# Eight attention heads set between projection parts and output-weight parts

**Trace summary.** The page is one execution under the profiler, slowest core; times in us unless marked ns, Lnnn a source line. Parts: engine busy times, 40 slices in busy tenths (PEclk is TensorE's granted clock), DMA queues, the critical chain, the costliest instruction groups (busy, mean ns, idle before and its releaser), DMA issues.

```text
span 1335.7 us, 20473 instructions
## 1 busy us (share of the span) xinstructions
PE 1265.2 (95%) x7055; PEld 1091.0 (82%) x7055; DVE 1027.1 (77%) x1269; ACT 868.9 (65%) x1074; POOL 67.0 (5%) x73
## 2 busy tenths in 40 slices
PE   2879999999998799999999999999999999999995
PEld 2868888888897588898898898898898898898894
DVE  7965555555545757798998988989989989989994
ACT  7725544444544534777778768768768778778783
POOL 3724000000000001000000000000000000000000
PEclk8899999999999699999999999999999999999998
DMA  7159965554380022999999999999999999999950
GB/s 128 33 109 326 372 202 186 192 183 134 121 302 4 3 94 68 375 387 348 339 370 337 344 368 340 340 375 340 334 380 337 333 379 326 344 376 331 344 217 34
DMA packets 129132, 349.05 MB, mean 261 GB/s; under 512 B 23088, under 2 KB 56048, under 8 KB 117616
## 3 DMA queue, kind: packets, MB, share of 16 engines
q1 hardware_dynamic: 129072, 348.27, 73.4%
HBM read 343.25 MB, written 2.62 MB: 259 GB/s over the span
## 4 chain that ended last, share of the span: by engine, by line
PE 89%; DVE 6%; ACT 2%; SPq 2%; issue 1%; DMA 0%; DVEq 0%; ACTq 0%
PE ps L1846 26%; PE ps L1848 26%; PE ps L1847 26%; PE ps L1676 4%; PE ps L2086 2%; SPq L452 2%; PE ps L1726 1%; PE ps L2127 1%; PE ps L2128 1%; PE ps L1741 1%; DVE xn L1309 1%; PE ps L1763 1%; ACT xn L727 0%; ACT uT L727 0%; DVE sc L1422 0%
## 5 line engine op out<-in xcount | busy, mean ns | idle before, releaser
L444 DVE TENSOR_TENSOR lo<-raw,hi 128x1024 fp32r<-128x1024 f32 (+1 forms) x668 | 754.4, 1170 | 208.3 <-ACT hi L438 192.1
L438 ACT ACTIVATE hi<-raw 128x1024 fp32r<-128x1024 f32 (+1 forms) x674 | 674.2, 1019 | 307.7 <-PE ps L1848 306.8
L1846 PE MATMUL ps<-hi,xeT_hi 128*128 128x512 f32 (+1 forms) x768 | 288.0, 375 | 0.0
L1848 PE MATMUL ps<-hi,xeT_lo 128*128 128x512 f32 (+1 forms) x768 | 285.1, 371 | 0.0
L1847 PE MATMUL ps<-lo,xeT_hi 128*128 128x512 f32 (+1 forms) x768 | 284.9, 371 | 0.0
L1846 PEld LDWEIGHTS ps<-hi,xeT_hi 128*128 128x128 f32 x768 | 144.5, 188 | 19.8 <-issue 0.2
L1848 PEld LDWEIGHTS ps<-hi,xeT_lo 128*128 128x128 f32 x768 | 144.2, 188 | 20.1
L1847 PEld LDWEIGHTS ps<-lo,xeT_hi 128*128 128x128 f32 x768 | 144.3, 188 | 19.7
L1846 PE MATMUL ps<-hi,turned_hi 128*128 128x512 f32 x352 | 137.0, 389 | 2.7 <-issue 2.7
L1848 PE MATMUL ps<-hi,turned_lo 128*128 128x512 f32 x352 | 137.3, 390 | 0.0
L1847 PE MATMUL ps<-lo,turned_hi 128*128 128x512 f32 x352 | 137.1, 389 | 0.0
(11 more groups left out here) (298 smaller groups left out, 1365.0 us busy)
## 6 DMA issues: line engine op xcount, KB each, us to landing
raw<-in_moe_w_gate_up_dram SPq DMA_DIRECT2D x256, 512.0 KB, 6.0
raw<-in_moe_w_down_dram SPq DMA_DIRECT2D x88, 1024.0 KB, 6.6
raw<-in_moe_w_gate_up_dram SPq DMA_DIRECT2D x128, 384.0 KB, 3.9
raw<-in_ffn_w_gate_up_dram SPq DMA_DIRECT2D x44, 512.0 KB, 5.6
raw<-in_attn_w_qkv_dram SPq DMA_DIRECT2D x24, 512.0 KB, 4.6
raw<-in_ffn_w_down_dram SPq DMA_DIRECT2D x22, 512.0 KB, 4.5
raw<-in_ssm_w_glu_dram SPq DMA_DIRECT2D x16, 512.0 KB, 6.2
raw<-in_attn_w_o_dram SPq DMA_DIRECT2D x8, 512.0 KB, 11.3
```

The source lines that it names most:

```text
L438: nc.scalar.activation(hi[at.slot(p)][:, 0:at.width(p)], raw[r][:, cols], ACT.Copy).then_inc(hi_ready, 1)
L444: dve.tensor_tensor(lo[at.slot(p)][:, 0:at.width(p)], raw[r][:, cols], hi[at.slot(p)][:, 0:at.width(p)].bitcast(F32), ALU.subtract).then_i ...
L1846: mm(o, left[0], right[0], start=first, stop=False)
L1848: return mm(o, left[1], right[0], start=False, stop=last)
```

**Timings so far.**

| what | us |
|---|---|
| measured, median of 3 | 1339.81 |
| the profiled execution's own time | 1337.39 |
| its span in the profile | 1335.7 |
| TensorE busy | 1265.2 (95%) |
| VectorE busy | 1027.1 (77%) |
| ScalarE busy | 868.9 (65%) |

**Task.**

```python
q, k, v = jnp.split(h @ w_qkv, 3, axis=-1)             # 1024 x 3072; 8 heads x 2 maps x 64
s = jnp.einsum('bhmqd,bhmkd->bhmqk', qb, k).astype(f32) * scale
s = s + bias_table[:, rel_bucket(rel)][None, :, None]
s = jnp.where((rel >= 0)[None, None, None], s, -jnp.inf)
p = jax.nn.softmax(s, axis=-1)
p = p[:, :, 0] - lam * p[:, :, 1]
o = jnp.einsum('bhqk,bhkd->bhqd', p.astype(v.dtype), v)
o = rms_norm(o, subln_g) * (1.0 - lambda_init)         # over the 128 features of a head
return o @ w_o                                         # 1024 x 1024, added to x
```

**Modification.** The projections go v (first half), q and k of heads 0 to 3, q and k of heads 4 to 7, v (second half): the order is 4, 0, 2, 1, 3, 5. Blocks of q and k are loaded so that a part holds 256 output columns of four row chunks, and two heads are complete after two parts. The scores, turns and sums of heads 0 to 3, and the scores of head 4, are set between the last twelve projection parts, on each engine at its place. For heads 4 to 7 the scores run two heads ahead; the output weights go by halves of the input features, so that the four parts for heads 0 to 3 can be used after those heads alone, two of them after the sums of head 5 and two after head 6. Root, scaling and turn are done in two halves of four heads. The scores, probabilities and turned probabilities move to parts of other buffers (v, kT, bias, gain), so that the next norm's gain is loaded after the last turn is copied. Scores, turns and sums have one PSUM buffer each. In the diff, longer runs of removed lines are left out; they stand in the kernel above.

```diff
@@ -95,6 +95,15 @@
 assert STAGE % PART_SLOTS == 0 and STAGE == 2 * RAW_SLOTS and 2 * FIRST_MOE % PART_SLOTS == 0
 
 
+
+
+QKV_ORDER = (4, 0, 2, 1, 3, 5)
+SIDE = 12
+SCORES_AT = {0: 0, 2: 1, 5: 2, 7: 3, 10: 4}
+TURN_AT = {3: 0, 5: 1, 8: 2, 10: 3}
+OUT_AT = {4: 0, 6: 1, 9: 2, 11: 3}
+
+
 def w_part(j):
 
     return 6 * j - 2 if j else 0
...
@@ -248,6 +253,21 @@
         kT = sa("kT", [P, H, SEQ])
 
         bias = xn[:, :, :].rearrange("p c d -> p (c d)").rearrange("p (h k) -> p h k", h=H)
+
+        def sc(h):
+            if h > 4 and h % 2:
+                return v[:, :, 0:3 * P]
+            return gain[:, 0:6 * P].rearrange("p (m k) -> p m k", m=2)
+
+        def probs(h):
+            if h < 4:
+                return v[:, 0, HALF:HALF + 3 * P]
+            return kT[:, 0:4, :].rearrange("p h t -> p (h t)")[:, h % 2 * 3 * P:(h % 2 + 1) * 3 * P]
+
+        def pT(h):
+            if h < 4:
+                return v[:, 1, HALF:HALF + 3 * P]
+            return bias[:, 0:4, :].rearrange("p h k -> p (h k)")[:, h % 2 * 3 * P:(h % 2 + 1) * 3 * P]
         attn_stack.close()
 
...
@@ -519,8 +539,13 @@
                     src, down_tile = mixer_src(gu_w, lambda j: dn_w[j], n - FIRST_FFN)
                 else:
 
-                    w, m = (qkv_w, (n - FIRST_QKV + 8) % (2 * QKV_BLOCKS)) if n < FIRST_WO else (wo_w, n - FIRST_WO)
-                    src = w[:, 4 * (m % 2):4 * (m % 2) + 4, m // 2 * BANK:(m // 2 + 1) * BANK]
+                    if n < FIRST_WO:
+                        w, k, m = qkv_w, (n - FIRST_QKV) % 2, QKV_ORDER[(n - FIRST_QKV) // 2]
+                    else:
+                        w, k, m = wo_w, (n - FIRST_WO) // 2, (n - FIRST_WO) % 2
+                    src = w[:, 4 * k:4 * k + 4, m * BANK:(m + 1) * BANK]
+                    if n < FIRST_WO and m < 4:
+                        src = w[:, :, m * BANK + k * SEQ:m * BANK + (k + 1) * SEQ]
                 load_tile(n % RAW_SLOTS, src, down_tile, halves)
 
             def load_gain(src):
...
@@ -563,7 +588,6 @@
                 if n == FIRST_QKV + RAW_SLOTS - 3:
                     sp.wait_ge(rel_out, 16)
                     sp.wait_ge(hT_ps, 2 * 2 * TC)
-                    load_gain(norm_ffn_g[1:2, :])
                     sp.dma_start(bias[:, :, :], bass.AP(rel_scratch, P - 1, [[H * RELW - 1, P], [RELW, H], [1, 2 * P]])
                                  ).then_inc(bias_in, 16)
             for n in range(FIRST_WO, FIRST_MOE):
...
@@ -616,6 +640,7 @@
                     load_expert_tile(first, 0, t)
                     if n == 0 and t == AHEAD - 1:
                         sp.wait_ge(pT_sb, H)
+                        load_gain(norm_ffn_g[1:2, :])
                         sp.dma_start(router[:, :, :], moe_router[0].rearrange("(dc p) e -> p dc e", p=P)
                                      ).then_inc(router_in, 16)
                 for t in range(RAW_SLOTS):
...
@@ -935,53 +960,85 @@
             act_e.wait_ge(lam_ready, 1)
             activation(lam[:, 2:4], lam[:, 0:2], ACT.Exp).then_inc(lam_ready, 1)
 
...
+            def projected(n, p):
+
+                kind, half = divmod(QKV_ORDER[n], 2)
+                for m in range(2):
+                    if kind == 2:
+                        o, full = v[:, m, half * BANK:(half + 1) * BANK], bank((2 if half == 0 else 0) + m)
                     else:
...
+                        o, full = (qT, kT)[kind][:, 4 * half + p - 1 + m, :], bank(p - 1 + m)[:, 0:SEQ]
+                    activation(o, full, ACT.Copy, scale=HD ** -0.5 if kind == 0 else 1.0).then_inc(qkv_sb, 1)
+
+            def exponentials(h):
                 act_e.wait_ge(max_done, h + 1)
                 for m in range(2):
                     for qb in range(2):
                         cols = slice(0, P) if qb == 0 else slice(P, 3 * P)
                         k = 2 * qb + m
-                        activation(sc[:, h % 2, m, cols], sc[:, h % 2, m, cols], ACT.Exp,
+                        activation(sc(h)[:, m, cols], sc(h)[:, m, cols], ACT.Exp,
                                    bias=asm[:, h % 2, k:k + 1], accum_out=asm[:, h % 2, 4 + k:5 + k]
                                    ).then_inc(exp_done, 1)
+
+            def turned_probs(h):
+                act_e.wait_ge(pT_ps, h + 1)
+                if h >= 4:
+                    act_e.wait_ge(o_ps, h - 1)
+                else:
+                    act_e.wait_ge(o_ps, h)
+                activation(pT(h), bank(6)[:, 0:3 * P], ACT.Copy).then_inc(pT_sb, 1)
+
+            def square_out(h):
+                act_e.wait_ge(o_ps, h + 1)
                 if h >= 1:
...
+                    act_e.wait_ge(osq_done, 2 * h)
+                for qb in range(2):
+                    activation(sqscr[:, qb, :], bank(7)[:, qb * P:(qb + 1) * P], ACT.Square,
+                               accum_out=osq[:, qb, h:h + 1]).then_inc(osq_done, 1)
+
+            def root_of_heads(k):
+                act_e.wait_ge(osq_done, 8 * (k + 1))
+                root(osq[:, :, 4 * k:4 * k + 4], 2 * HD)
+
+            def hT_of_heads(k):
+                act_e.wait_ge(lam_ready, 3)
+                for c in range(TC):
+                    act_e.wait_ge(oT_ps, 2 * k + c + 1)
+                    activation(hT_hi[:, 4 * k:4 * k + 4, c * P:(c + 1) * P],
+                               bank((1 + 2 * c, 4 + c)[k]).rearrange("p (dc t) -> p dc t", dc=4),
+                               ACT.Copy, scale=sub_gain[:, :]).then_inc(hi_sides, 1)
+
+            for n in range(QKV_BLOCKS):
+                for p in range(4):
+                    k = 4 * n + p - SIDE
+                    if k in TURN_AT:
+                        turned_probs(TURN_AT[k])
+                    if k in OUT_AT:
+                        square_out(OUT_AT[k])
+                    if k - 1 in SCORES_AT:
+                        exponentials(SCORES_AT[k - 1])
+                    split_hi(act_e, Before, 2 * FIRST_QKV + 4 * n + p + PART_SLOTS)
+                    if p == 3 or p == 1 and QKV_ORDER[n] < 4:
+                        projected(n, p)
+            exponentials(5)
+            root_of_heads(0)
+            for h in range(4, H):
+                turned_probs(h)
+                square_out(h)
+                if h + 2 < H:
+                    exponentials(h + 2)
+                if h == 4:
+                    hT_of_heads(0)
+                elif h < H - 1:
+                    for p in range(2 * h - 10, 2 * h - 8):
+                        split_hi(act_e, Before, 2 * FIRST_WO + p + PART_SLOTS)
+            root_of_heads(1)
+            hT_of_heads(1)
+            for p in range(4, 4 * WO_BLOCKS):
                 if p == 4 * (WO_BLOCKS - 1):
                     act_e.wait_ge(router_in, 16)
                     activation(router_hi[:, :, :], router[:, :, :], ACT.Copy).then_inc(router_hi_ready, 1)
-                    square(0, wo_add, TC * WO_BLOCKS - 1)
+                    square(0, wo_add, WO_BLOCKS)
                 if p < 4 * WO_BLOCKS - 2:
                     split_hi(act_e, Before, 2 * FIRST_WO + p + PART_SLOTS)
             square(1, wo_add, TC * WO_BLOCKS)
...
@@ -1408,16 +1465,17 @@
             step(tt(lam[:, 4:5], lam[:, 3:4], lam[:, 2:3], sub))
             step(ts(lam[:, 4:5], lam[:, 4:5], -LAMBDA_INIT, None, add))
             ts(sub_gain[:, :], sub_gain[:, :], 1.0 - LAMBDA_INIT, None, mul).then_inc(lam_ready, 1)
-            for n in range(4 * QKV_BLOCKS):
-                split_lo(dve, Before, 2 * FIRST_QKV + PART_SLOTS + n)
-            dve.wait_ge(bias_in, 16)
 
             def scores(h):
-                if h >= 2:
-                    dve.wait_ge(probs_ready, h - 1)
+                if h == 0:
+                    dve.wait_ge(bias_in, 16)
+                if h > 4:
+                    dve.wait_ge(o_ps, 4)
+                if h >= 1:
+                    dve.wait_ge(probs_ready, h if h <= 4 else h - 1)
                 dve.wait_ge(sc_ps, h + 1)
-                s = sc[:, h % 2, :, :]
-                scores_ps = bank(2 * (h % 2), 2).rearrange("p (m k) -> p m k", m=2)[:, :, 0:3 * P]
+                s = sc(h)
+                scores_ps = bank(4, 2).rearrange("p (m k) -> p m k", m=2)[:, :, 0:3 * P]
                 tt(s[:, :, 0:P], scores_ps[:, :, 0:P], bias[:, h, P:2 * P].unsqueeze(1).to_broadcast([P, 2, P]), add)
                 tt(s[:, :, P:3 * P], scores_ps[:, :, P:3 * P], bias[:, h, :].unsqueeze(1).to_broadcast([P, 2, 2 * P]),
                    add).then_inc(sc_sb, 1)
@@ -1436,58 +1494,72 @@
                 step(dve.reciprocal(st[:, 8:12], st[:, 4:8]))
 
                 step(ts(st[:, 9:12:2], st[:, 9:12:2], lam[:, 4:5], None, mul))
-                if h >= 2:
-                    dve.wait_ge(pT_ps, h - 1)
+                if h >= 1:
+                    dve.wait_ge(pT_ps, h if h < 4 else h - 1)
                 for qb in range(2):
                     cols = slice(0, P) if qb == 0 else slice(P, 3 * P)
-                    step(ts(probs[:, h % 2, cols], sc[:, h % 2, 0, cols], st[:, 8 + 2 * qb:9 + 2 * qb], None, mul))
```

(245 more changed lines are left out.)

46 lines of the change are left out of this document (removed).

**Forecast.** Every head's turn was taken to wait for VectorE, with TensorE's clock at 0.72. Terms 12 + 28 + 6 + 11 + 0.7 = 58 us for 74, a gain of 16 us, one left to new waits: 1325 us, range 1317 to 1332.

**Effect.** The edit saved 0.81% of the run time.

The changed kernel took 1327.88 us (median of 6 executions, 1326.15 to 1334.01), the kernel before beside it 1340.13 us (6 executions, 1338.77 to 1341.65): 12.3 us less, ratio 0.9919 with a 95% interval from 0.9894 to 0.9945. In a later comparison of the same two kernels it took 1330.75 us against 1340.81 us, ratio 0.9914 (0.9882 to 0.9946).

The account below looks back on a forecast made before the run.

Parts of the forecast that it names:

- the projections would grow by 12 us, without a stall: Projections with heads 0 to 3 and head 4's scores between parts: about 12 us longer, at 2.7 us a head, hardly a stall.
- heads 4 to 7, with four output parts among them, would need 28 us: Heads after the projections: about 28 us, an estimate, with some 24 us of VectorE work and 21 us of TensorE work.
- these loads: Heads 4 to 7: ScalarE gets two more table loads, named beside the chain that fills no engine alone; no separate size.
- the end of attention would be shorter: After the last head's squares: about 10 us falls to some 6 us, four output parts (11 us) remain, norm addition costs 0.7 us.
- the sum would be 16 us, less one for new waits: Last projection to last output product, with projection growth: 58 us for 74, a gain of 16 us, one left to new waits.
- The feared way to a slower kernel: VectorE's and ScalarE's queues hold splits behind waiting heads, TensorE's clock falls: all 16 us and 5 more lost, 1345 us; slower 0.04.

**Why the prediction was right, and which of its terms was not.**

**The main cause.** Heads 0 to 3, and the scores of head 4, stand between projection parts, where TensorE always has other products to do while a head waits for VectorE and ScalarE. With all heads back behind the projections and the rest of the change kept, the gain was gone in either order of TensorE's list: the kernel took 1349.5 us with each turn ahead of the scores two heads on, as the changed kernel has them, and 1341.25 us with these scores first, as in the kernel before. The latter is ratio 1.0011 (0.9999 to 1.0023) to the kernel before, against 0.9919 and 0.9914 for the changed kernel, whose gain was 12.3 and 10.1 us in two comparisons. What the placing alone is worth depends on the order of that list: with the turn first on both sides 18.8 us (1349.5 against 1330.75 us), with the scores first on both sides 6.8 us by the medians (1341.25 against 1334.48 us). In the one trace of each of the latter two, first without and then with heads among the projections, it is 10.2 us from the start of the projections to the end of attention (window in us, its length, busy time of PE, PEld, DVE, ACT and POOL with instructions, granted clock, DMA share, GB/s):

```profile
361.40:501.60 140.20, 123.49 (x788) 107.02 (x787) 80.82 (x147) 69.65 (x171) 0.00 (x0) 0.90 0.33 119
359.10:489.10 130.00, 117.62 (x788) 103.35 (x787) 80.17 (x147) 68.50 (x170) 0.00 (x0) 0.96 0.36 128
```

The rest of the change, the output weights between heads 4 to 7 and the end of attention in two halves, shows no gain when it stands without the placing: by the medians 1.9 us longer than the kernel before.

**That the projections would grow by 12 us, without a stall.** Right. They grew by 12.2 us at a granted clock of 1.00, for 12 us forecast. Four heads and one more set of scores had been put at 2.7 us of TensorE a head, scaled to full clock from a stretch at 0.72; TensorE waited only 2.4 us for the probabilities of these heads. VectorE and ScalarE had work for a head and for the splits in every two or three parts, and the splits run six parts ahead.

**That heads 4 to 7, with four output parts among them, would need 28 us.** This is the term that was mis-sized: they needed 34.2 us (35.6 us in a second trace). The 28 us were not added up from rows: they were an estimate set 4 us above the 24 us of work that VectorE had there, with the reason that no engine was filled, so that the output parts would vanish in the waits of the chain. For the kernel before, the same stretch had been put at about 42 us and was 43.4 us long. With the four output parts taken out from among the heads, the heads took 26.3 us: the 10.9 us of output parts lengthened them by 7.9 us, and the kernel lost only 1.9 us by the medians (1332.6 against 1330.75 us). The engines work through their lists in order, and the head chain queues behind what was put in to fill its gaps. The largest such places are in TensorE's list: two output parts stand ahead of the turn of head 6, and two ahead of the turn of head 7. VectorE's last instruction for each head's probabilities, and TensorE's turn of them:

```profile
458.04 0.48 DVE L1502 SCALAR_TENSOR_TENSOR kT<-gain,asm,kT 128x256 f32<-128x256 f32 x1
461.69 0.49 PE L1748 MATMUL ps<-ident,kT 128*128 128x128 f32 x3
465.62 0.48 DVE L1502 SCALAR_TENSOR_TENSOR kT<-v,asm,kT 128x256 f32<-128x256 f32 x1
469.69 0.49 PE L1748 MATMUL ps<-ident,kT 128*128 128x128 f32 x3
```

The probabilities lie ready for 3.2 and 3.6 us while TensorE makes output products. ScalarE's list at head 6 shows a smaller place, where the copy of the turned probabilities, for which TensorE waits, comes after a weight split:

```profile
461.95 1.06 ACT L458 ACTIVATE hi<-raw 128x1024 fp32r<-128x1024 f32 x1 [1.66 <-PE ps L1920]
462.91 0.47 ACT L752 ACTIVATE xn<-ps 128x384 f32<-128x384 f32 x1
```

TensorE had ended the turn at about 462.2 us and got its copy at 463.4 us. The Trainium skill states the order itself on its page "PSUM — Partial Sum Buffer", section "Engine vs sequencer instructions": ScalarE's and VectorE's queues are strictly first in, first out. The trace agrees: the copy at 462.91 us starts behind the split at 461.95 us.

**Smaller parts of the same miss.** Ahead of head 4 TensorE stood idle for 5.95 us (438.6 to 444.6 us), since VectorE did the last weight split, the copy of head 3's output and the scores of head 5 (2.1 us) before it combined head 4, whose exponentials had ended at 437.8 us; an order with head 4 first wasn't tried. The first root needs two table loads of 1.28 us in ScalarE's list between exponentials. With this root left out, the copy of head 5's turned probabilities came 1.1 us earlier; by the medians the kernel took 1327.93 us beside 1330.75 us, but the executions overlap. The prediction had named these loads, but as work beside the chain. And from the copy of head 5's turned probabilities to that of head 6, with two output parts between them, the changed kernel took 9.4 and 10.8 us at granted clocks of 0.82 and 0.70 in its two traces; two kernels close to it, one without the first root and one with the scores ahead of the turn, took 8.0 us at 1.00.

**That the end of attention would be shorter.** Right. Root, scaling, turn and both halves for four heads instead of eight, four output parts instead of eight after them, and one more addition before the norm: 10 - 6, 11 and 0.7 us had been foreseen, 14.3 us in sum, and the stretch from the last head's squares to the squares of the last tokens fell from 33.2 to 19.9 us, by 13.3 us.

**That the sum would be 16 us, less one for new waits.** Measured: 12.2 - 9.2 - 13.3 = -10.3 us up to the end of attention, 12.3 us by the medians. The time of 1327.9 us lies in the range from 1317 to 1332 us, and the forecast of 1325 us is 3 us too low; the heads' term alone was too low by 6.2 us in the first trace, and the sum of the traced stages falls 5 to 6 us short of the forecast. That the medians come nearer is not explained by a trace and counts as luck.

**The feared way to a slower kernel**, splits held back behind waiting head steps until TensorE runs dry at half clock, did not come about: the projections kept 1.00, and the heads' stretch rose from 0.68 to 0.85. A part of it is there: after the 5.95 us in which TensorE stood idle, its granted clock was 0.50 from 444.5 to 450 us, and it was low again over the first output products (0.61 from 453 to 456 us), at the cost named above (1.4 and 2.8 us against the kernels at 1.00). Held back were not the splits but the heads.

**What to carry to other kernels.**

A latency chain over three engines did best here beside work that all three have anyway, at a distance of two or three steps between its parts, as with the projections: four heads then cost little more than TensorE's own share. Filling such a chain with work in its own stretch can pay little, since each engine's list is worked through in order and each piece put in may stand ahead of the next link; here 10.9 us of output products gave 2 to 3 us. Judge the parts of a change one by one: this one's second half, built alone, is slower by 8.7 us or level, depending on the order of two items in TensorE's list. And compare kernels that differ in one thing: the placing measured 18.8 us under one order of those items and 6.8 us under the other.

**What the runs showed of the chip that was not expected.**

The granted clock of TensorE can differ between executions of one program, also far behind the place of a change. In two executions of one program, the same matmuls after the output weights (192 and 191 in the two records) took 25.7 us at a granted clock of 0.93 in one and 24.0 us at 1.00 in the other; what TensorE did up to there was the same program, with a stretch at 0.85 and at 0.81 some 20 us before. TensorE was busy 23.6 of these 25.7 us; from 516 to 522 us the granted clock was 0.51, nearly all of it the lower level, 1.2 GHz, with TensorE busy throughout. From the end of this window to the end of the span the two executions differ by another 2.2 us. Together these 4 us are a third of the gain of the change. Ahead of the projections, where the kernels hardly differ in their work, the eight traces, one execution each, took from 358.7 to 362.9 us. So a comparison of such kernels needs many executions, and a trace has to be looked at for the clock in stages that the change doesn't touch.
